# Third mixer: a half projection ahead of the scores, exponents of the first levels within attention's end, carried states after the levels

## The chip, the cores and the metric

The kernel runs on one core of a Trainium2 chip. Its time is the device time of one execution in microseconds (us). TensorE (PE) multiplies matrices, VectorE (DVE) and ScalarE (ACT) do elementwise work, SyncE (SP) issues the transfers from HBM. Each engine works through its own list of instructions in order and waits on semaphores that the others count up.

## The reference

Two transformer blocks in float32 on 256 rows of width 1024, three mixers and three expert layers in all. The change lies in the mixer of the second block, the third of the program. It makes one projection of 5400 columns, from which two branches work:

```
h = rmsnorm(x, attn_norm);  proj = h @ w_in
nsa_q, nsa_kv, nsa_gate, hg_q, hg_f, hg_i, hg_g, merge = split(proj)
# branch 1: attention, 8 heads, three branches (compressed, selected, window), gated sum
o = gate0 * softmax(q k_cmp) v_cmp + gate1 * softmax(q k_sel) v_sel + gate2 * softmax(q k_win) v_win
# branch 2: recurrence with a decay per key, chunks of 64 rows
bcum = cumsum(log_f)                       # in the chunk
o_inter = (qc * exp(bcum)) @ state
attn[t, s] = sum_k qc[t,k] kc[s,k] exp(bcum[t,k] - bcum[s,k])     for s <= t
o_intra = attn @ vc
state = exp(b_last) * state + (kc * exp(b_last - bcum)).T @ vc
mixed = sigmoid(merge) * (o_nsa @ w_br_nsa, norm(o_hg) * silu(hg_g) @ w_br_hg);  x = x + mixed @ w_out
x = x + experts(rmsnorm(x, ffn_norm))
```

## The kernel before

The third mixer is `second_mixer_stage`. The projection's 5400 columns are cut into 11 blocks of up to 512 columns (`IN_2`); the weights of a block come from HBM into one of three slots (`ring`). For each block TensorE makes two results of 128 rows, in PSUM banks 0 and 1, and ScalarE's `keep(n, t)` copies a result to SBUF, which frees its bank. Blocks 0 to 4 run first. The other six are cut into 24 half projections of 8 matmuls in the trace (`QUARTERS`, numbered 0 to 23: block 5 + i // 4, rows (i // 2) % 2, half i % 2), which TensorE puts between the steps of the two branches, so that it has work while the others answer. A first half waits for the slot's weights and for the keep of the block before in the same bank, a second half for nothing.

Attention runs over 12 units (two tiles of 128 rows, two groups of heads, three branches). TensorE's loop holds four stages: in step n it makes the output of unit n - 3, turns the probabilities of unit n - 2, scores unit n and runs a half projection. VectorE scales a score and takes its maximum (`scale`), ScalarE takes the exponentials, VectorE normalises, TensorE turns, ScalarE copies the turned probabilities, TensorE makes the output, and VectorE keeps the outputs of three units together (`keep_output`). The scores lie in PSUM banks 2 and 3. In these banks the sums of decays stood before, so the scores wait for `exped`, ScalarE's exponentials of the sums.

The recurrence's pairs of rows within a chunk are made in six levels (`LEVELS`, distances 32 to 1) and a diagonal. For a level VectorE subtracts sums (`exponents`, counted in `asked`), ScalarE takes the exponential (`level_exp`), VectorE multiplies keys and queries by it (`factors`, `split`), TensorE compares them (`compare`, banks 2 and 3 or 4 and 5 in turn), and VectorE adds the masked result up (`collect`, `added_up`). TensorE runs a half projection behind each comparison. The updates of the state for three chunks are 24 matmuls in the trace, into banks 6, 7 and 5; they wait for the last kept output. `carry` makes the states from them on VectorE (`St`). When everything is collected (`ready`), TensorE makes the recurrent outputs from the pairs and the states.

Behind that come the two branch projections, the mix and the output projection. SP's queue holds, in this order, the ring's loads, the norm weights, the router and the expert weights; the norm weights wait for the mixed rows (`mix_ready`).

Of the kernel before, what the change touches and what calls it, by code (L numbers as in the profile page):

```python
# [7 lines left out]
ALU = mybir.AluOpType  # L8
# [3 lines left out]
P = 128  # L12
# [15 lines left out]
CHUNKS = TOK // CHUNK  # L28
# [12 lines left out]
class Stage:  # L41
# [7 lines left out]
    def sem(self, name):  # L49
        self.sems.append(self.nc.alloc_semaphore(name=f"{self.name}_{name}"))  # L50
        return self.sems[-1]
# [1652 lines left out]
HG_HEADS, HG_K, HG_V = 4, 128, 128  # L1704
# [504 lines left out]
def second_mixer_stage(nc, ring, done, x, h, hT, w, opening, norm_w, consts, arena, psum, banks, plan, final_norm, store):  # L2209
# [23 lines left out]
    dec = arena.take([HG_HEADS, CHUNKS])  # L2233
    St = arena.take([CHUNKS - 1, HG_HEADS, HG_V])
# [15 lines left out]
    A, tmp = PT[:, 0], PT[:, 1]  # L2250
# [24 lines left out]
    upd, asked, level_exp, split, level, added_up, ready, hg_outs = (  # L2275
        sem(n) for n in ("upd", "asked", "level_exp", "split", "level", "collected", "ready", "hg_outs"))
# [8 lines left out]
    UNITS = [(t, s, branch) for t in range(TILES) for s in range(2) for branch in range(3)]  # L2285
# [9 lines left out]
    QUARTERS = [(n, t, part) for n in range(5, BLOCKS) for t in range(TILES) for part in range(2)]  # L2295

    with nc.Block() as block:
# [31 lines left out]
        def _(pe):  # L2329
            def project(n, t, part=None):  # L2330

                lo, hi_ = (0, DC) if part is None else (part * 4, part * 4 + 4)
                width = IN_2[n][1] - IN_2[n][0]
                if lo == 0:
                    ring.wait(pe, n)
                    if n:
                        pe.wait_ge(kept[t], n)
                for k in range(lo, hi_):
                    m = nc.tensor.matmul(banks[t][:, 0:width], hT[:, k, t * P:(t + 1) * P], ring.tile(n, DC, width)[:, k, :],  # L2339
                                         start=(k == 0), stop=(k == DC - 1))  # L2340
                if hi_ == DC:
                    m.then_inc(made[t], 1)
# [82 lines left out]
            def turn_unit(u):  # L2425

                nk, t, s, branch = keys_of(u)
                nkt, wd = -(-nk // P), min(P, nk)
                pe.wait_ge(normed, u + 1)
                if u:  # L2430
                    pe.wait_ge(pt_copied, u)
                for i in range(4):
                    for kt in range(nkt):
                        m = nc.tensor.transpose(T[0:wd, i * nkt + kt, :], L[:, u % 2, i, kt * P:kt * P + wd], ident[:, :])  # L2434
                m.then_inc(turned, 1)

            def output_unit(u):

                nk, t, s, branch = keys_of(u)
                nkt, wd, group = -(-nk // P), min(P, nk), u // 3  # L2440
                pe.wait_ge(pt_copied, u + 1)
                if u == 0:
                    pe.wait_ge(hq_copied, 2)
                if branch == 0 and group >= 2:
                    pe.wait_ge(o_kept, group - 1)
                for i in range(2):
                    for kt in range(nkt):
                        for j in range(2):
                            v = vc[:, s, :] if branch == 0 else kv[:, kt, 1 + 2 * branch, s, :]
                            m = nc.tensor.matmul(banks[6 + group % 2][64 * j:64 * j + 64, i * P:(i + 1) * P], v,  # L2450
                                                 PT[0:wd, u % 2, (j * 2 + i) * nkt + kt, :], start=(branch == 0 and i == 0),
                                                 stop=(branch == 2 and kt == nkt - 1), skip_group_check=True)
                m.then_inc(outs, 1)

            pe.wait_ge(exped, 1)
            for n in range(len(UNITS) + 3):
                if n >= 3:
                    output_unit(n - 3)
                if 2 <= n < len(UNITS) + 2:
                    turn_unit(n - 2)  # L2460
                if n < len(UNITS):
                    score(n)
                project(*QUARTERS[n])
            project(*QUARTERS[len(UNITS) + 3])

            pe.wait_ge(decayed, 1)
            pe.wait_ge(o_kept, 4)
# [88 lines left out]
        def _(act):  # L2556
            def keep(n, t):

                a, z = IN_2[n]
                act.wait_ge(made[t], n + 1)  # L2560
                nc.scalar.activation(pr[:, t, a:z], banks[t][:, 0:z - a], ACT.Copy, scale=open_root[:, t:t + 1]).then_inc(kept[t], 1)
# [62 lines left out]
                if n >= 2 and n % 2 == 0:  # L2624
                    keep(*QUARTERS[n - 1][0:2])
            keep(*QUARTERS[13][0:2])
            keep(*QUARTERS[15][0:2])
            for n in range(len(LEVELS)):
                act.wait_ge(asked, n + 1)
                nc.scalar.activation(ex[:, n % 2], ex[:, n % 2], ACT.Exp).then_inc(level_exp, 1)  # L2630
                if n >= 2 and n % 2 == 0:
                    keep(*QUARTERS[16 + n - 1][0:2])
            for i in (21, 23):
# [23 lines left out]
        def _(dve):  # L2657
            link = Chain(dve, step)
# [122 lines left out]
            def keep_output(group):  # L2781

                t, s = group // 2, group % 2
                dve.wait_ge(outs, 3 * group + 3)
                nc.vector.tensor_copy(oT[:, 2 * s:2 * s + 2, t * P:(t + 1) * P],
                                      banks[6 + group % 2][:, 0:2 * P].rearrange("p (i n) -> p i n", i=2)).then_inc(o_kept, 1)

            for n in range(len(UNITS) + 3):
                if n < len(UNITS):
                    scale(n)  # L2790
                if 1 <= n < len(UNITS) + 1:
                    normalise(n - 1)
                if n >= 3 and (n - 3) % 3 == 2:
                    keep_output((n - 3) // 3)

            def halves(ap, m):
                v4 = ap.rearrange("p (n two m) -> p n two m", two=2, m=m)
                return v4[:, :, 0, :], v4[:, :, 1, :]

            def exponents(n):  # L2800
                m = LEVELS[n]
                (b0, b1), (e0, e1) = halves(flat(b), m), halves(ex[:, n % 2], m)
                r = b0[:, :, m - 1:m].to_broadcast([P, HG_HEADS * TOK // (2 * m), m])
                nc.vector.tensor_tensor(e0, r, b0, ALU.subtract)
                link(nc.vector.tensor_tensor(e1, b1, r, ALU.subtract))
                dve.sem_inc(asked, 1)

            def factors(n):
                m = LEVELS[n]
                e0, e1 = halves(ex[:, n % 2], m)  # L2810
                dve.wait_ge(level_exp, n + 1)
                nc.vector.tensor_tensor(halves(kl[:, n % 2], m)[0], halves(flat(hkT), m)[0], e0, ALU.mult)
                link(nc.vector.tensor_tensor(halves(ql[:, n % 2], m)[1], halves(flat(hqT), m)[1], e1, ALU.mult))
                dve.sem_inc(split, 1)

            def collect(n):

                dve.wait_ge(level, n + 1)
                mask = levels[:, n * P:(n + 1) * P].unsqueeze(1).to_broadcast([P, 4, P])
                dst = tmp if n else A  # L2820
                for i in range(2):
                    r = nc.vector.tensor_tensor(dst[:, 4 * i:4 * i + 4, :],
                                                banks[2 + 2 * (n % 2) + i].rearrange("p (u k) -> p u k", u=4), mask, ALU.mult)
                link(r)
                dve.sem_inc(added_up, 1)
                if n:
                    link(nc.vector.tensor_tensor(A, A, tmp, ALU.add))

            def carry():

                dve.wait_ge(upd, 1)
                for c in range(CHUNKS - 1):
                    u3 = banks[(6, 7, 5)[c]].rearrange("p (h v) -> p h v", h=HG_HEADS)
                    if c == 0:
                        link(nc.vector.tensor_copy(St[:, 0], u3))
                    else:
                        link(nc.vector.tensor_tensor(St[:, c], St[:, c - 1], dec[:, :, c:c + 1].to_broadcast([P, HG_HEADS, HG_V]), ALU.mult))
                        link(nc.vector.tensor_tensor(St[:, c], u3, St[:, c], ALU.add))

            last = len(LEVELS)  # L2840
            exponents(0)
            for n in range(last + 2):
                if n + 1 < last:
                    exponents(n + 1)
                if n < last:
                    factors(n)
                if n == 0:
                    carry()
                if n:
                    collect(n - 1)  # L2850
            dve.sem_inc(ready, 1)

            dve.wait_ge(row_landed, 32)
# [1313 lines left out]
```

## Time and profile before

| | |
|---|---|
| median of 3 runs | 2080.59 us (2079.81 to 2084.55) |
| the profiled execution | 2080.71 us, its span 2078.9 us |
| mean granted clock of TensorE | 0.986 |
| TensorE busy, whole span | 1921.3 us (92%) |
| VectorE, ScalarE busy | 553.4 us (27%), 366.9 us (18%) |

The span runs from the first to the last instruction; all times of rows are counted from its start. The third mixer lies between about 1319 and 1599 us, the experts behind it. A matmul of float32 operands stands in the trace as two instructions, so a half projection of four matmuls in the list of instructions is a group of 8.

### The profile page before, as it was taken

The page shows a single profiled execution, that of the slowest core. Times are in us where ns is not written, and L with a number is a line of the kernel's source. Part 1 is how long each engine was busy: PE and PEld are TensorE (multiplying, and loading weights), DVE is VectorE, ACT ScalarE, POOL GpSimd, SP SyncE. Part 2 cuts the span into 40 slices and gives each one's busy share as a digit, 9 for nine tenths or more (in the row PEclk, how much of TensorE's full clock was granted, in tenths as well). Part 3 has the DMA queues.
Part 4 walks back from the last instruction along what each step waited for, and adds up shares of the span by engine and source line. Part 5 has one row for each costly group of instructions (what it writes and reads, how often), then busy time and mean ns, then how long its engine had stood idle before and what let it go on. Part 6 is the DMA issues. An engine that isn't in the chain of part 4 may idle for free. (4 is left out here: it accounts for less than half of the span.)

```text
span 2078.9 us, 28524 instructions
## 1 busy us (share of the span) xinstructions
PE 1921.3 (92%) x11326; PEld 996.5 (48%) x11326; DVE 553.4 (27%) x1284; ACT 366.9 (18%) x823; POOL 3.1 (0%) x7
## 2 busy tenths in 40 slices
PE   6899999988898899999989988999999999998887
PEld 3443555544444345555544444454555555544443
DVE  1244422211212233522221212324553311111112
ACT  1232300000000232310000000224222211111111
POOL 0000000000000000000000000000000000000000
PEclk8999999999999999999999999999999999999999
DMA  9968899999999875799999999742237899999996
GB/s 336 306 213 321 366 425 424 426 424 427 424 426 408 298 263 198 314 424 422 426 424 427 424 427 423 229 146 98 82 113 304 372 425 424 426 424 426 425 427 279
DMA packets 128785, 727.28 MB, mean 350 GB/s; under 512 B 19279, under 2 KB 25658, under 8 KB 79562
## 3 DMA queue, kind: packets, MB, share of 16 engines
q1 hardware_dynamic: 125712, 724.62, 86.2%
q10 hardware_dynamic: 3002, 1.64, 0.5%
q8 instruction: 53, 0.87, 0.2%
q14 instruction: 18, 0.15, 0.0%
HBM read 724.39 MB, written 1.84 MB: 349 GB/s over the span
## 5 line engine op out<-in xcount | busy, mean ns | idle before, releaser
L296 PE MATMUL psum<-arena,norm_w 128*64 128x256 f32 x6144 | 702.0, 382 | 51.9 <-DMA arena<-in_moe_w_dram 31.8
L296 PEld LDWEIGHTS psum<-arena,norm_w 128*64 128x64 f32 x6144 | 435.0, 137 | 317.6 <-issue 56.2
L327 PE MATMUL psum<-arena,hT 128*64 128x512 f32 x1536 | 351.3, 599 | 34.0 <-DMA arena<-in_moe_w_dram 21.5
L403 DVE TENSOR_TENSOR hT<-psum,arena 64x512 f32<-64x512 f32 x128 | 88.1, 689 | 521.1 <-PE psum L327 520.2
L327 PEld LDWEIGHTS psum<-arena,hT 128*64 128x64 f32 x1536 | 107.8, 137 | 243.9 <-issue 220.9
L486 ACT ACTIVATE hT<-psum 128x256 f32<-128x256 f32 x96 | 36.8, 383 | 1005.9 <-PE psum L296 1005.9
L347 PE MATMUL psum<-hT 128*128 128x512 f32 x384 | 177.6, 605 | 7.7 <-DVE hT L403 6.0
L2339 PE MATMUL psum<-arena,hT 128*128 128x512 f32 (+1 forms) x352 | 153.1, 584 | 0.5 <-DVE hT L2690 0.5
L347 PEld LDWEIGHTS psum<-hT 128*128 128x128 f32 x384 | 69.0, 189 | 97.9 <-issue 85.0
L727 DVE COPY hT<-psum 128x256 f32<-128x256 f32 x96 | 40.8, 425 | 263.3 <-PE psum L315 263.3
L2339 PEld LDWEIGHTS psum<-arena,hT 128*128 128x128 f32 x352 | 65.1, 192 | 68.0 <-issue 65.3
L399 DVE COPY hT<-psum 64x512 f32<-64x512 f32 x32 | 22.2, 694 | 259.1 <-PE psum L327 259.1
L477 ACT COPY norm_w<-arena 128x256 f32 x192 | 78.6, 409 | 70.1 <-issue 70.0
L3656 PE MATMUL psum<-arena,hT 128*128 128x512 f32 x192 | 85.2, 597 | 0.0
L3068 PE MATMUL psum<-arena,hT 128*128 128x512 f32 (+1 forms) x160 | 66.6, 571 | 1.6 <-PEq L984 1.6
L3656 PEld LDWEIGHTS psum<-arena,hT 128*128 128x128 f32 x192 | 35.8, 191 | 44.5 <-issue 44.5
L725 DVE TENSOR_TENSOR hT<-hT,psum 128x256 f32<-128x256 f32 x96 | 40.5, 422 | 32.6 <-ACT hT L486 29.8
L3068 PEld LDWEIGHTS psum<-arena,hT 128*128 128x128 f32 x160 | 30.5, 195 | 33.7 <-issue 32.3
L653 DVE TENSOR_SCALAR arena<-const_iota,arena 128x32 f32<-128x32 f32 x204 | 46.6, 296 | 0.1
L315 PE MATMUL psum<-const_ident,hT 128*128 128x128 f32 x192 | 43.3, 307 | 1.7 <-DVE hT L725 1.7
L315 PEld LDWEIGHTS psum<-const_ident,hT 128*128 128x128 f32 x192 | 30.4, 203 | 21.2 <-issue 18.7
L399 ACT COPY hT<-psum 64x512 f32<-64x512 f32 x32 | 18.5, 578 | 118.1 <-PE psum L327 118.1
(419 smaller groups left out, 1230.1 us busy)
## 6 DMA issues: line engine op xcount, KB each, us to landing
arena<-in_moe_w_dram SPq DMA_DIRECT2D x192, 2048.0 KB, 36.3
arena<-in_w_gate_dram SPq DMA_DIRECT2D x32, 2048.0 KB, 32.4
arena<-in_w_up_dram SPq DMA_DIRECT2D x32, 2048.0 KB, 33.3
arena<-in_w_down_dram SPq DMA_DIRECT2D x32, 2048.0 KB, 30.9
arena<-in_ada_w_dram SPq DMA_DIRECT2D x24, 2048.0 KB, 15.3
arena<-in_w_in_dram SPq DMA_DIRECT2D x10, 2048.0 KB, 8.3
arena<-in_odd_w_in_dram SPq DMA_DIRECT2D x6, 2048.0 KB, 9.6
arena<-in_even_w_in_dram SPq DMA_DIRECT2D x4, 2048.0 KB, 18.4
```

Source lines behind the costliest of these rows:

```text
L296: m = nc.tensor.matmul(out[64 * half:64 * half + 64, :], xw[:, u, c, :], w[:, c, half * HALF:(half + 1) * HALF], start=(c == 0), stop=(c = ...
L315: m = nc.tensor.transpose(HT[:, c, :], hm[:, c::2], ident[:, :])
L327: m = nc.tensor.matmul(bank_Y[64 * half:64 * half + 64, :], hTs[:, k % 2, (k // 2) * 64:(k // 2) * 64 + 64], experts.slots[slot][2][:, k, ...
L347: nc.tensor.matmul(bank_acc[2 * t + half][:, :], selT[:, t, :], y[:, half, :], start=False, stop=False, skip_group_check=True).then_inc(sc ...
L399: return eng_copy(y[BLOCK * u:BLOCK * (u + 1), half, :], bank_Y[64 * half:64 * half + 64, :])
L403: return nc.vector.tensor_tensor(y[BLOCK * u:BLOCK * (u + 1), half, :], bank_Y[rows, :], gate2[rows, half * 512:half * 512 + 512], ALU.mult)
L477: m = nc.scalar.copy(xw[:, u, :, t * SEATS:(t + 1) * SEATS], sorted_x[:, :, t, bass.ds(start, SEATS)])
L653: m = nc.vector.tensor_scalar(selw[:, t, at:at + SEATS], iota[:, 0:SEATS], slots[:, t, bass.ds(g, 1)], comb[:, t, bass.ds(g, 1)], ALU.is_e ...
L727: nc.vector.tensor_copy(hTs, HT).then_inc(hT_copied, 1)
L2339: m = nc.tensor.matmul(banks[t][:, 0:width], hT[:, k, t * P:(t + 1) * P], ring.tile(n, DC, width)[:, k, :], start=(k == 0), stop=(k == DC ...
L3068: m = nc.tensor.matmul(side_bank("P", n, t)[:, 0:width], hT[:, k, t * P:(t + 1) * P], blocks.tile(("P", n))[:, k, :], start=(k == 0), stop ...
L3656: m = nc.tensor.matmul(side_bank("P", n, t), hT[:, c, t * P:(t + 1) * P], ring.tile(n, DC, 512)[:, c, :], start=(c == 0), stop=(c == DC - 1))
```

## The change

TensorE runs half projection 0 ahead of the wait for `exped`, and each step of attention's loop then runs the next one; one half instead of two stands behind the last output. VectorE's loop no longer keeps the last output group at its end: `exponents(0)`, `exponents(1)` and `factors(0)` come first, then the last `keep_output`. The states are no longer made in one go behind level 0: `free_last_update` copies the update in bank 5, which level 1 will use, into the place of the last state, and `carry` makes the states ahead of the last collection. It needs one instruction more. ScalarE's last keep of attention's projections, half 15, moves behind the second exponential of the levels.

```
-            for n in range(len(UNITS) + 3):
...
+            project(*QUARTERS[0])
             pe.wait_ge(exped, 1)
             for n in range(len(UNITS) + 3):
...
-                project(*QUARTERS[n])
-            project(*QUARTERS[len(UNITS) + 3])
+                project(*QUARTERS[n + 1])
...
             keep(*QUARTERS[13][0:2])
-            keep(*QUARTERS[15][0:2])
             for n in range(len(LEVELS)):
                 act.wait_ge(asked, n + 1)
                 nc.scalar.activation(ex[:, n % 2], ex[:, n % 2], ACT.Exp).then_inc(level_exp, 1)
+                if n == 1:
+                    keep(*QUARTERS[15][0:2])
...
-            for n in range(len(UNITS) + 3):
+            for n in range(len(UNITS) + 1):
...
-                if 1 <= n < len(UNITS) + 1:
+                if n:
                     normalise(n - 1)
                 if n >= 3 and (n - 3) % 3 == 2:
                     keep_output((n - 3) // 3)
...
+            def update(c):
+                return banks[(6, 7, 5)[c]].rearrange("p (h v) -> p h v", h=HG_HEADS)
+
+            def free_last_update():
+
+                dve.wait_ge(upd, 1)
+                link(nc.vector.tensor_copy(St[:, 2], update(2)))
+
             def carry():
 
-                dve.wait_ge(upd, 1)
-                for c in range(CHUNKS - 1):
...
+                decayed_by = lambda c: dec[:, :, c:c + 1].to_broadcast([P, HG_HEADS, HG_V])
+                moved = tmp[:, 0:HG_HEADS, :]
+                link(nc.vector.tensor_copy(St[:, 0], update(0)))
+                link(nc.vector.tensor_tensor(St[:, 1], St[:, 0], decayed_by(1), ALU.mult))
+                link(nc.vector.tensor_tensor(St[:, 1], update(1), St[:, 1], ALU.add))
+                link(nc.vector.tensor_tensor(moved, St[:, 1], decayed_by(2), ALU.mult))
+                link(nc.vector.tensor_tensor(St[:, 2], St[:, 2], moved, ALU.add))
 
             last = len(LEVELS)
             exponents(0)
-            for n in range(last + 2):
+            exponents(1)
+            factors(0)
+            keep_output(len(UNITS) // 3 - 1)
+            for n in range(1, last + 2):
                 if n + 1 < last:
                     exponents(n + 1)
+                if n == 1:
+                    free_last_update()
                 if n < last:
                     factors(n)
-                if n == 0:
+                collect(n - 1)
+                if n == last:
                     carry()
-                if n:
-                    collect(n - 1)
             dve.sem_inc(ready, 1)
```

TensorE at the start of attention, before: the turned queries (L2348), the scores of units 0 to 2 (L2421), half projections (L2339), the turned probabilities (L2434).

```order
421 L2348 MATMUL psum<-const_ident,arena 128x128 x8
422 L2421 MATMUL psum<-arena 128x15 x4
423 L2339 MATMUL psum<-arena,hT 128x512 x4
424 L2421 MATMUL psum<-arena 128x128 x4
425 L2339 MATMUL psum<-arena,hT 128x512 x4
426 L2434 MATMUL psum<-const_ident,h 15x128 x4
427 L2421 MATMUL psum<-arena 128x128 x4
```

The same place of the changed kernel:

```order
421 L2348 MATMUL psum<-const_ident,arena 128x128 x8
422 L2339 MATMUL psum<-arena,hT 128x512 x4
423 L2421 MATMUL psum<-arena 128x15 x4
424 L2339 MATMUL psum<-arena,hT 128x512 x4
425 L2421 MATMUL psum<-arena 128x128 x4
426 L2339 MATMUL psum<-arena,hT 128x512 x4
427 L2434 MATMUL psum<-const_ident,h 15x128 x4
428 L2421 MATMUL psum<-arena 128x128 x4
```

A half projection now stands between the turned queries and the first scores, and each later one is one place earlier against the scores.

TensorE from the end of attention to level 1, before: outputs (L2450), half projections (L2339), the updates (L2471), the comparisons (L2484).

```order
470 L2339 MATMUL psum<-arena,hT 128x512 x4
471 L2450 MATMUL psum<-arena 64x128 x8
472 L2339 MATMUL psum<-arena,hT 128x512 x8
473 L2471 MATMUL psum<-arena 128x128 x12
474 L2484 MATMUL psum<-arena 128x128 x8
475 L2339 MATMUL psum<-arena,hT 128x512 x4
476 L2484 MATMUL psum<-arena 128x128 x8
```

The same place of the changed kernel:

```order
471 L2339 MATMUL psum<-arena,hT 128x512 x4
472 L2450 MATMUL psum<-arena 64x128 x8
473 L2339 MATMUL psum<-arena,hT 128x512 x4
474 L2471 MATMUL psum<-arena 128x128 x12
475 L2484 MATMUL psum<-arena 128x128 x8
476 L2339 MATMUL psum<-arena,hT 128x512 x4
477 L2484 MATMUL psum<-arena 128x128 x8
```

One half projection of the two between the last output and the updates is gone.

VectorE behind the last normalised unit, before: the last kept output (L2785), the exponents of levels 0 and 1 (L2804, L2805), the factors of level 0 (L2812, L2813), the five instructions of the states (L2835 to L2838), the exponents of level 2.

```order
485 L2785 COPY arena<-psum 128x2x128
486 L2804 TENSOR_TENSOR arena<-arena 128x16x32
487 L2805 TENSOR_TENSOR arena<-arena 128x16x32
488 L2804 TENSOR_TENSOR arena<-arena 128x32x16
489 L2805 TENSOR_TENSOR arena<-arena 128x32x16
490 L2812 TENSOR_TENSOR arena<-arena 128x16x32
491 L2813 TENSOR_TENSOR arena<-arena 128x16x32
492 L2835 COPY arena<-psum 128x512
493 L2837 TENSOR_TENSOR arena<-arena 128x512
494 L2838 TENSOR_TENSOR arena<-psum,arena 128x512
495 L2837 TENSOR_TENSOR arena<-arena 128x512
496 L2838 TENSOR_TENSOR arena<-psum,arena 128x512
```

The same place of the changed kernel, whose lines are numbered one higher (the kept output is L2786, the copy of the last update L2836):

```order
485 L2805 TENSOR_TENSOR arena<-arena 128x16x32
486 L2806 TENSOR_TENSOR arena<-arena 128x16x32
487 L2805 TENSOR_TENSOR arena<-arena 128x32x16
488 L2806 TENSOR_TENSOR arena<-arena 128x32x16
489 L2813 TENSOR_TENSOR arena<-arena 128x16x32
490 L2814 TENSOR_TENSOR arena<-arena 128x16x32
491 L2786 COPY arena<-psum 128x2x128
492 L2805 TENSOR_TENSOR arena<-arena 128x64x8
493 L2806 TENSOR_TENSOR arena<-arena 128x64x8
494 L2836 COPY arena<-psum 128x512
495 L2813 TENSOR_TENSOR arena<-arena 128x32x16
496 L2814 TENSOR_TENSOR arena<-arena 128x32x16
```

The kept output has moved behind the first factors, and of the states only one copy stands ahead of the factors of level 1; the other five instructions are rows 522 to 526, ahead of the last collection.

## Rows read from the trace of the kernel before

**Rows 1.** Busy time by stretch: length, then PE, PEld, DVE, ACT, POOL, clock, DMA, GB/s.

```profile
1400.00:1489.00 89.00, 86.74 (x431) 44.75 (x430) 35.87 (x75) 37.27 (x125) 0.00 (x0) 1.00 0.27 95
...
1640.00:1645.00 5.00, 2.97 (x16) 1.51 (x14) 1.12 (x2) 2.22 (x5) 0.00 (x0) 0.76 1.00 426
```

**Rows 2.** Waits of TensorE, 1400 to 1560 us: total, times, longest.

```profile
PE psum L2421 <- ACT arena L2603: 2.3, 1, 2.3
PE psum L2484 <- DVEq L2814: 1.9, 2, 1.0
```

**Rows 3.** TensorE in order of time, start of attention: start, duration, work, [idle before].

```profile
1401.60 1.04 PE L2348 MATMUL psum<-const_ident,arena 128*128 128x128 f32 x8
1404.90 0.62 PE L2421 MATMUL psum<-arena 64*128 64x15 f32 x8 [2.26 <-ACT arena L2603]
```

**Rows 4.** TensorE in order of time, attention to the recurrent outputs.

```profile
1453.47 3.70 PE L2339 MATMUL psum<-arena,hT 128*128 128x512 f32 x8
...
1481.65 7.13 PE L2339 MATMUL psum<-arena,hT 128*128 128x512 f32 x16
1488.71 2.26 PE L2471 MATMUL psum<-arena 64*128 64x128 f32 x24
1491.89 2.05 PE L2484 MATMUL psum<-arena 128*128 128x128 f32 x16 [0.92 <-DVEq L2814]
1493.78 3.60 PE L2339 MATMUL psum<-arena,hT 128*128 128x512 f32 x8
1498.41 2.05 PE L2484 MATMUL psum<-arena 128*128 128x128 f32 x16 [1.03 <-DVEq L2814]
1500.29 3.60 PE L2339 MATMUL psum<-arena,hT 128*128 128x512 f32 x8
1503.73 1.95 PE L2484 MATMUL psum<-arena 128*128 128x128 f32 x16
1505.51 3.60 PE L2339 MATMUL psum<-arena,hT 128*128 128x512 f32 x8
...
1533.26 0.38 PE L2495 MATMUL psum<-arena 128*128 128x128 f32 x2
```

**Rows 5.** VectorE in order of time, last kept output and levels.

```profile
1481.77 0.43 DVE L2785 COPY arena<-psum 128x256 f32<-128x256 f32 x1 [8.92 <-PE psum L2450]
...
1491.93 0.69 DVE L2835 COPY arena<-psum 128x512 f32<-128x512 f32 x1
...
1495.56 0.69 DVE L2804 TENSOR_TENSOR arena<-arena 128x512 f32<-128x512 f32 x1
...
1497.00 0.69 DVE L2812 TENSOR_TENSOR arena<-arena 128x512 f32<-128x512 f32 x1
...
1505.45 0.69 DVE L2804 TENSOR_TENSOR arena<-arena 128x512 f32<-128x512 f32 x1
...
1511.04 0.69 DVE L2804 TENSOR_TENSOR arena<-arena 128x512 f32<-128x512 f32 x1
```

**Rows 6.** ScalarE in order of time: a keep, the last copied probabilities, the first levels.

```profile
1452.30 0.67 ACT L2561 ACTIVATE arena<-psum,norm_sums 128x512 f32<-128x512 f32 x1
...
1477.30 1.01 ACT L2616 COPY arena<-psum 128x1024 f32<-128x1024 f32 x1 [3.88 <-PE psum L2434]
...
1488.82 0.69 ACT L2561 ACTIVATE arena<-psum,norm_sums 128x512 f32<-128x512 f32 x1 [7.40 <-PE psum L2339]
1489.41 1.99 ACT L2630 ACTIVATE arena<-arena 128x1024 f32<-128x1024 f32 x2
```

**Rows 7.** The ring's loads (L2156), and SP's wait for the mixed rows (L2885).

```profile
DMA to landing us min/median/max: 7.7/8.0/9.1
...
SPq L948 <- DVEq L2885: 16.3, 1, 16.3
```

**Rows 8.** TensorE in order of time, one expert step early and one late.

```profile
1642.54 5.36 PE L296 MATMUL psum<-arena,norm_w 128*64 128x256 f32 x32 [2.03 <-ACT norm_w L477]
...
1930.88 3.67 PE L296 MATMUL psum<-arena,norm_w 128*64 128x256 f32 x32 [0.79 <-DMA arena<-in_w_up_dram]
```

More of the change, by code:

```diff
@@ L2827, in collect @@
                     link(nc.vector.tensor_tensor(A, A, tmp, ALU.add))
-            def carry():
-                dve.wait_ge(upd, 1)
-                for c in range(CHUNKS - 1):
[L2833 to L2838, printed above, removed]
+            def update(c):
[3 more added lines that the diff above has]
+                link(nc.vector.tensor_copy(St[:, 2], update(2)))
+            def carry():
+                decayed_by = lambda c: dec[:, :, c:c + 1].to_broadcast([P, HG_HEADS, HG_V])
[5 more added lines that the diff above has]
+                link(nc.vector.tensor_tensor(St[:, 2], St[:, 2], moved, ALU.add))
             last = len(LEVELS)
             exponents(0)
-            for n in range(last + 2):
+            exponents(1)
+            factors(0)
+            keep_output(len(UNITS) // 3 - 1)
+            for n in range(1, last + 2):
                 if n + 1 < last:
                     exponents(n + 1)
+                if n == 1:
+                    free_last_update()
                 if n < last:
                     factors(n)
-                if n == 0:
+                collect(n - 1)
+                if n == last:
                     carry()
-                if n:
-                    collect(n - 1)
             dve.sem_inc(ready, 1)
```

## The prediction

> **What bounds the kernel now.** The change lies in one stage, the third mixer, so I read that stretch alone. First the busy time by stretch: from 1400 to 1489 us TensorE is busy 86.74 of 89 us at a granted clock of 1.00 [rows 1]. Then the waits of TensorE from 1400 to 1560 us: only two names count, ScalarE's last exponential of the decays (2.3 us, once) and VectorE's factors of the levels (1.9 us in two waits) [rows 2]. So TensorE sets the time here, and all a reordering can win is these three pauses. Then the engines in order of time, to see what each pause waits for.
>
> TensorE ends its transposes and stands 2.26 us until the scores may overwrite the banks that ScalarE reads [rows 3]. At the other end of attention it runs two half projections in a row (from 1481.65), the 24 update matmuls (1488.71), pauses 0.92 us, compares level 0 (1491.89), projects (1493.78), pauses 1.03 us, compares level 1 (1498.41) [rows 4]. VectorE had nothing to do for 8.92 us before it kept the last output at 1481.77 [rows 5]; ScalarE had nothing for 7.40 us and started the first two exponentials of the levels only at 1489.41, behind the keep of a projection that TensorE had just ended [rows 6]. After that keep VectorE spends 1491.93 to 1495.56 on the carried states, ahead of the factors of level 1 [rows 5]. So the chain that delays levels 0 and 1 is keep, exponentials, factors, states: late by order, not by work.
>
> An end shown for a TensorE group is modelled: a half projection is shown busy 3.60 us, yet the group behind it starts 3.44 us after it (1500.29 to 1503.73) [rows 4]. An idle time behind a group is therefore shown 0.16 us too small.
>
> **The change part by part.** *Half projection first.* It needs its weights, a bank and nothing of ScalarE's exponentials. Its bank was already freed, since TensorE's transposes ahead of it wait for the same keeps. Its weights are asked for when block 2 is through, two blocks (four times 2 x 3.44 us) ahead, and a load lands in 9.1 us at the most [rows 7], so they are there. It starts at 1401.60 + 1.04 - 0.16 = 1402.48 [rows 3] and takes 3.53 us, half of the 7.06 between 1481.65 and 1488.71 [rows 4]. The first scores come at 1406.01 instead of 1404.90: attention moves 1.11 us later. In exchange only one half follows the last output, so the updates start at 1488.71 + 1.11 - 3.53 = 1486.29: **2.42 us won**.
>
> What it may cost: six projections in attention now stand one score earlier than the keep that frees their bank. The narrowest case: that keep ends on ScalarE at 1452.30 + 0.67 = 1452.97 [rows 6], and the projection that will then wait for it stands where one starts now at 1453.47 [rows 4]. Margin 0.50 us; both sides hang on the same scores, so both move by 1.11. I take 0; if the margin fails by d, it costs d.
>
> *First exponents within attention's end.* ScalarE's copy of the last probabilities moves from 1477.30 to 1478.41 and ends at 1479.42; the keep behind it no longer has to wait, its projection being one place earlier; 0.6 us later the exponential of level 0 starts, and two take 1.99 us [rows 6]: done at 1481.0 and 1482.0. VectorE's four subtractions (1.44 us a pair, 1495.56 to 1497.00 [rows 5]) fit into its 8.92 us of idleness. Factors of level 0 are done at 1482.5. The last output, now behind them, is kept at 1483.3 (TensorE ends it near 1482.8). The updates wait for that keep: margin 3.0 us to 1486.29. The keep that stood ahead of the exponentials now stands behind the second one; the third exponential waits behind it until 1487.0, when nobody needs it yet. Level 0 is compared right behind the updates: 0.92 + 0.16 won, and the comparison itself takes 1.78 instead of 1.89 us from start to start [rows 4]: **1.19 us won**.
>
> *States late.* VectorE waits for the updates (end near 1488.5), copies one bank (0.69 us), then makes the factors of level 1: done at 1490.7. TensorE wants them behind the next projection, at 1486.29 + 2.10 + 1.78 + 3.44 = 1493.61: margin 2.9 us. The pause is gone: 4.63 becomes 3.44 us (1493.78 to 1498.41 against 1500.29 to 1503.73), and the comparison again 1.78 for 1.88: **1.29 us won**. One VectorE instruction is added (six for the states, before five in 3.63 us [rows 5], about 0.73 us), at a place where it waits anyway.
>
> *Levels 2 to 5.* Each costs VectorE 5.59 us (1505.45 to 1511.04 [rows 5]) but TensorE only 1.78 + 3.44 = 5.22, so VectorE loses 0.37 us a level, and ScalarE's exponentials of levels 3 and 5 stand behind keeps that wait for TensorE. Walking it through with the durations above, the factors are ready 3.8, 1.9, 1.6 and 1.9 us ahead of levels 2 to 5. The states then take 3.63 us between the last two collections, and the sum is ready at 1525.5 against 1528.4: margin 2.9.
>
> *Sum*: 2.42 + 1.19 + 1.29 = **4.90 us**, so the outputs of the recurrence start at 1528.36 instead of 1533.26 [rows 4]. No DMA is added. SP's ring of weights follows TensorE's counts, and what comes behind (norm weights, router, first expert weights) waits in SP's queue 16.3 us for the mixed rows that VectorE makes from the projections' end [rows 7]; experts' loads and matmuls move together. The profiled execution took 2080.71 us (span 2078.9 and 1.8 around it), 0.12 above the median of the runs shown, 2080.59. 2080.71 - 4.90 = **2075.8**. Bounds of the sum: the idle times as shown, without the 0.16s and the shorter comparisons, are 2.26 + 0.92 + 1.03 = 4.21 (2076.5); more than 4.90 isn't there to win.
>
> **The clock.** After a stretch with pauses the clock falls: from 1640 to 1645 us the mean grant is 0.76, between the levels of 1.2 and 2.4 GHz [rows 1], behind a pause of 2.03 us, and 32 matmuls take 5.36 us where the same 32 take 3.67 later [rows 8], 1.69 more. The pause of 2.26 us at 1402 cost nothing of this kind. The Trainium skill, "TensorE: Matmul & The Clock Gate", section "What's actually happening", says that the gate judges activity in windows that run free of the program. By that rule a program 4.9 us earlier may lose or gain such a stretch further down, 1.7 us either way; the mean clock shown above neither confirms nor excludes it.
>
> **The rivals.**
> 1. *Only half of it works* (2.42 at attention's start, or the 2.48 of the levels): about 2078.2. For it: the two ends depend on different engines, and the 0.50 us at a bank is thin. Against: the other margins are 1.6 us and more.
> 2. *The shift costs a stretch of clock*: 4.90 - 1.7 = 3.2, 2077.5. For: 5.36 against 3.67 [rows 8], at a place that comes after the change. Against: it can as well go the other way (2074.1).
> 3. *The gain doesn't reach the end*: if the experts' weights were fetched regardless of the mixer, the end would stay: 2080.6. Against: SP's wait of 16.3 us shows them behind the mixer [rows 7].
> 4. *Slower: VectorE becomes the bound of the levels.* Place: the factors of levels 1 to 5 behind the wait for the updates. At 5.59 against 5.22 us a level it can't catch up what it loses. It begins to cost once VectorE is 1.6 us later than worked out, and outweighs the 4.90 from 6.5 us on; at 8 us it would be 2080.7 + 1.5 = 2082.2. For: the wait is new and all factors queue behind it. Against: it is 8.9 us of idleness that is filled with work taken from this very stretch.
>
> **How the numbers follow.** My forecast (all three pauses gone, everything behind moves along) gets 0.62; rival 1 0.14, rival 2 0.12, rival 3 0.06, rival 4 0.06. About 0.2%, 4.2 us, is what a measurement of this kernel tells from no change. The forecast lies 0.7 us beyond that: faster 0.62. Rivals 1 to 3 lie within it: 0.32. Slower: 0.06. The range reaches from the clock won (2074.0) over rivals 2 and 1 to 2078.5 and leaves out rivals 3 and 4.
>
> **What would show it.** In the profile of the changed kernel: no pause ahead of the first scores, which start about 1406.0; updates at about 1486.3; no pause ahead of the comparisons; recurrent outputs at about 1528.4; the first exponential of the levels on ScalarE near 1480; VectorE's only long wait there the one for the updates. What would make it wrong: a pause of TensorE before a projection in attention (bank), one before levels 3 to 5 (VectorE late), one before the updates (last output kept late), or the right 4.9 us at 1528 and a different gain at the end (clock).

## The result, and the profile after

| | median | lowest to highest | runs |
|---|---|---|---|
| before | 2079.81 us | 2075.5 to 2084.55 | 7 |
| changed | 2072.93 us | 2070.3 to 2076.2 | 7 |

The ratio is 0.9971, with a 95% interval of 0.9958 to 0.9984: 6.0 us less, anything from 3.3 to 8.7 (the two medians are 6.9 apart). The forecast of a gain (4.90 us, faster) came true; the time lies 1.1 us below the stated range of 2074.0 to 2078.5. The profiled execution took 2070.30 us, its span is 2068.5, 10.4 less than the span before.

First the place of the change. TensorE in order of time (start, duration, work, idle before), the rows that answer to [rows 3] and [rows 4]:

```profile
1397.67 1.04 PE L2348 MATMUL psum<-const_ident,arena 128*128 128x128 f32 x8
1398.54 3.60 PE L2339 MATMUL psum<-arena,hT 128*128 128x512 f32 x8
1402.07 0.62 PE L2421 MATMUL psum<-arena 64*128 64x15 f32 x8
...
1478.82 3.70 PE L2339 MATMUL psum<-arena,hT 128*128 128x512 f32 x8
1482.45 2.26 PE L2471 MATMUL psum<-arena 64*128 64x128 f32 x24
1484.65 2.05 PE L2484 MATMUL psum<-arena 128*128 128x128 f32 x16
1486.54 3.60 PE L2339 MATMUL psum<-arena,hT 128*128 128x512 f32 x8
1489.97 1.95 PE L2484 MATMUL psum<-arena 128*128 128x128 f32 x16
...
1524.73 0.38 PE L2495 MATMUL psum<-arena 128*128 128x128 f32 x2
```

No row has an idle time any more. Of the waits of TensorE from 1400 to 1560 us [rows 2] one small one is listed, behind the recurrent outputs, which the kernel before has too:

```profile
PE psum L2526 <- ACT arena L2648: 0.3, 1, 0.3
```

Call the distance from the turned queries to the first recurrent output the stretch: 1533.26 - 1401.60 = 131.66 us before [rows 3, 4], 1524.73 - 1397.67 = 127.06 now. The change wins **4.60 us** here. Of the 10.4 us between the two spans, 5.8 arose elsewhere: the turned queries themselves come 3.93 us earlier, ahead of all that was changed (in the two later profiles of the changed kernel they come at 1400.15 and 1404.96 us, so this isn't its doing), and 1.87 us come behind the stretch.

VectorE and ScalarE, the rows that answer to [rows 5] and [rows 6]:

```profile
1477.05 0.69 DVE L2813 TENSOR_TENSOR arena<-arena 128x512 f32<-128x512 f32 x1 [4.38 <-ACT arena L2629]
1477.66 0.69 DVE L2814 TENSOR_TENSOR arena<-arena 128x512 f32<-128x512 f32 x1
1478.94 0.42 DVE L2786 COPY arena<-psum 128x256 f32<-128x256 f32 x1 [0.60 <-PE psum L2450]
...
1484.76 0.69 DVE L2836 COPY arena<-psum 128x512 f32<-128x512 f32 x1 [4.19 <-PE psum L2471]
1485.48 0.69 DVE L2813 TENSOR_TENSOR arena<-arena 128x512 f32<-128x512 f32 x1
1486.09 0.68 DVE L2814 TENSOR_TENSOR arena<-arena 128x512 f32<-128x512 f32 x1
```

```profile
1449.47 0.67 ACT L2561 ACTIVATE arena<-psum,norm_sums 128x512 f32<-128x512 f32 x1
...
1475.38 0.69 ACT L2561 ACTIVATE arena<-psum,norm_sums 128x512 f32<-128x512 f32 x1
1475.96 2.00 ACT L2629 ACTIVATE arena<-arena 128x1024 f32<-128x1024 f32 x2
1482.56 0.69 ACT L2561 ACTIVATE arena<-psum,norm_sums 128x512 f32<-128x512 f32 x1 [4.60 <-PE psum L2339]
```

The exponentials of levels 0 and 1 run at 1475.96, before the last half projection has even started, and the keep that stood ahead of them now waits alone, at 1482.56. The factors of level 1 end at 1486.77, 3.2 us ahead of the comparison at 1489.97.

### The profile page after: what moved, and what is told of

Read it like the earlier page. It is cut to its first block and busy times, and to the rows that moved or that the text cites. A ratio compares the mean times of both kernels' runs of the same rounds, so it can differ in the third digit from the quotient of the medians.

```text
span 2068.5 us, 28526 instructions
## 1 busy us (share of the span) xinstructions
PE 1913.1 (92%) x11326; PEld 992.0 (48%) x11326; DVE 553.9 (27%) x1285; ACT 366.8 (18%) x823; POOL 3.1 (0%) x7
## 5 line engine op out<-in xcount | busy, mean ns | idle before, releaser
L2339 PE MATMUL psum<-arena,hT 128*128 128x512 f32 (+1 forms) x352 | 154.1, 587 | 0.5 <-DVE hT L2691 0.5
L2339 PEld LDWEIGHTS psum<-arena,hT 128*128 128x128 f32 x352 | 65.3, 193 | 68.0 <-issue 65.3
```

## Two theories, and experiments on the order

Theory A: the change wins 4.6 us in its stretch, and all else that differs between two profiles is TensorE's clock, which falls at other places in each execution. Theory B: where the clock falls belongs to the program's place in time, and the change, by moving everything behind it forward, has won such places for good. Rivals C, D and E doubt the parts of the change.

**Each part alone.** The half projection without the rest, then the rest without the half projection:

```
# half_only: the kernel before, with on TensorE
+            project(*QUARTERS[0])
             pe.wait_ge(exped, 1)
...
-                project(*QUARTERS[n])
-            project(*QUARTERS[len(UNITS) + 3])
+                project(*QUARTERS[n + 1])
# levels_only: the changed kernel with these lines of TensorE as before
```

> Only the half projection ahead of the scores; VectorE and ScalarE as before. Theory A: the pause of 2.26 us is gone, the pauses of 0.92 and 1.03 us ahead of levels 0 and 1 stay, the stretch takes 129.3 us (2.3 less than before), the time 2.3 us less, ratio 0.9989. Rival C (the two parts need each other: the exponentials of the levels come as late after the updates as before, or later, since the updates now come 2.3 us earlier): the pauses grow by what was won, the stretch stays at 131.7.

> Only the exponents, the kept output, the keep and the states in their new order; TensorE's order as before. Theory A: the pause of 2.26 us stays, those of 0.92 and 1.03 us are gone, the stretch takes 129.4 us, the time 2.3 us less, ratio 0.9989. Rival C: one of the two pauses stays, and the stretch is between 130.4 and 131.7.

TensorE in half_only, then in levels_only:

```profile
1401.84 1.04 PE L2348 MATMUL psum<-const_ident,arena 128*128 128x128 f32 x8
1402.72 3.60 PE L2339 MATMUL psum<-arena,hT 128*128 128x512 f32 x8
...
1489.81 2.05 PE L2484 MATMUL psum<-arena 128*128 128x128 f32 x16 [0.91 <-DVEq L2814]
...
1496.31 2.05 PE L2484 MATMUL psum<-arena 128*128 128x128 f32 x16 [1.02 <-DVEq L2814]
...
1531.17 0.38 PE L2495 MATMUL psum<-arena 128*128 128x128 f32 x2
```

```profile
1401.53 1.04 PE L2348 MATMUL psum<-const_ident,arena 128*128 128x128 f32 x8
1404.83 0.62 PE L2421 MATMUL psum<-arena 64*128 64x15 f32 x8 [2.26 <-ACT arena L2603]
...
1490.84 2.05 PE L2484 MATMUL psum<-arena 128*128 128x128 f32 x16
...
1496.16 1.95 PE L2484 MATMUL psum<-arena 128*128 128x128 f32 x16
...
1530.92 0.38 PE L2495 MATMUL psum<-arena 128*128 128x128 f32 x2
```

Each leaves exactly the pauses of the other part. The stretch takes 129.33 and 129.39 us: 2.33 and 2.27 us won, together 4.60. The parts are independent; rival C falls. The ratios are 0.9993 (0.9981 to 1.0005) and 0.9991 (0.9980 to 1.0003): by times alone neither could be told from no change.

**The keep back ahead of the exponentials.**

```
             keep(*QUARTERS[13][0:2])
+            keep(*QUARTERS[15][0:2])
             for n in range(len(LEVELS)):
...
-                if n == 1:
-                    keep(*QUARTERS[15][0:2])
```

> The changed kernel, but with ScalarE's keep of half 15 ahead of the exponentials, where it was. By the order: the first exponential waits for the last half projection, the factors of level 0 and the last kept output behind them come 1.4 and 1.8 us later, and the updates wait for it: a pause of 3.6 us ahead of the updates, the stretch 130.7 us. Rival E (VectorE's order alone did it): no pause, 127.1 us.

TensorE, then VectorE, then the busy time and clock of the stretch behind it (length, PE, PEld, DVE, ACT, POOL, clock, DMA, GB/s):

```profile
1493.11 4.09 PE L2471 MATMUL psum<-arena 64*128 64x128 f32 x24 [3.71 <-DVE arena L2785]
1497.12 2.92 PE L2484 MATMUL psum<-arena 128*128 128x128 f32 x16
1499.88 3.60 PE L2339 MATMUL psum<-arena,hT 128*128 128x512 f32 x8
```

```profile
1491.10 0.69 DVE L2812 TENSOR_TENSOR arena<-arena 128x512 f32<-128x512 f32 x1 [11.56 <-ACT arena L2630]
```

```profile
1489.00:1500.00 11.00, 7.29 (x42) 6.70 (x42) 4.90 (x8) 3.63 (x4) 0.00 (x0) 0.69 0.51 192
```

The pause is 3.71 us, as worked out (3.6): without this one line moved, the whole second part is lost, and rival E falls. That the line would win the part by itself, with VectorE's order as before, no run shows. The stretch takes 133.53 us (1404.54 to 1538.07), not 130.7: the clock fell in the pause (0.69), and the 24 updates took 4.01 us from start to start instead of 2.20, the comparison behind them 2.76 instead of 1.89. That is 2.7 us more, and the stretch is 1.9 us longer than in the kernel before; the single time was 2083.77 us. A pause of TensorE can cost more than its length.

**The states early again.**

```
                 if n == 1:
                     free_last_update()
+                    carry()
...
-                if n == last:
-                    carry()
```

> The changed kernel, but with the states made in one go ahead of the factors of level 1, as before the change (2.9 us more of VectorE there). Walking through with the durations of the trace: factors of level 1 ready 0.1 us ahead of TensorE, of levels 3 and 4 0.7 and 0.3 us ahead, so no pause and the stretch stays at 127.1 us: the late states win nothing once the exponents are early. Rival D (the states are what delays level 1): the pause of 1.0 us is back, the stretch 128.2 us or more.

```profile
1494.40 2.05 PE L2484 MATMUL psum<-arena 128*128 128x128 f32 x16 [0.38 <-DVEq L2815]
```

That row of TensorE is the comparison of level 1. The pause is back at 0.38 us, and the stretch is 127.70 (1401.56 to 1529.26; the single time was 2074.71 us): with the exponentials early, the late states are worth 0.6 us. The expectation of no pause missed: it worked with 2.9 us of VectorE's work where the five instructions take 3.63. Rival D, the whole pause of 1.0 us back, falls: the states alone account for 0.38 of it, and the rest went once the exponentials came early.

## Experiments on the rest of the difference

**Both kernels again.**

> The kernel before, unchanged, to see how much one execution differs from the next. Theory A (the change wins 4.6 us in its own stretch, 131.66 to 127.06 us from the turned queries to the first recurrent output, and all else that differs between the two profiles is TensorE's clock, which falls at other places in each execution): ratio 1.000 within 0.1%, the stretch again 131.7 us, but the 1319 us ahead of the third mixer differ by 1 to 3 us from 1319.1, and the stretches of low clock are not the same ones (10.2 us long in sum at 1600 to 1650 us before need not be there). Theory B (the places of low clock belong to the program and the change shifts them): the falls near 1605 and 1642 us are there again.

> The changed kernel, unchanged. Theory A: the stretch again 127.1 us, and falls of the clock behind the mixer, near 1597 and 1634 us, in some executions, so that this profile need not be free of them; ratio 0.9978 (4.6 us) within 0.1%. Theory B: no fall near 1597 and 1634 us, and a ratio of 0.9965 to 0.9971 again (6 to 7 us).

The kernel before against itself gave 1.0013 (1.0001 to 1.0024), outside the 0.1% that theory A allowed; the changed kernel again gave 0.9972 (0.9960 to 0.9984), inside theory A's band and next to theory B's. The unchanged kernel's 34 runs beside these went from 2074.26 to 2086.5 us: single times of one program spread by 12 us, and even an interval from many runs moved by 0.13%. In the profiles the stretches are 131.65 and 127.06, equal to the first ones within 0.01 us. What moves is around them. The two falls of the clock behind the mixer in the first profile were not both there again: in before_again the group behind the pause at 1640 us runs at full clock (3.67 us, not 5.36), and one fall lies at the gather of the experts' rows (5.53 us for a group that takes 3.98 at full clock). In after_again the group at 1636.30 us has the fall that theory B excluded.

Three looks more at the kernel before and one at the changed one:

> The kernel before, one profile more. In both its profiles so far the clock falls a last time some 17 us ahead of the end (a group of 16 matmuls takes 5.35 us instead of 3.65), in the eight profiles of the other kernels it never does; from the gather of the experts to the end that makes 466.4 and 467.7 us against 464.5 to 465.1. Theory A (a draw of each execution): it is missing in at least one of three further profiles. Theory B (it belongs to where this program stands in time): it is there in all three.

> The kernel before, a second profile more. Theory A: the last fall of the clock is missing in at least one of the three looks; theory B: it is there in all three, and 1.7 to 2.5 us of the measured difference come from it.

> The kernel before, a third profile more, with the same expectation: theory A, the last fall is missing in at least one of the three looks; theory B, it is in all three.

> The changed kernel, one profile more. Under both theories the stretch from the turned queries to the first recurrent output takes 127.06 us. Theory B: no fall of the clock 17 us ahead of the end, 464.7 us from the gather on; theory A: it can be there.

The same group near the end, in before_look1, before_look2 and after_look1:

```profile
2065.27 3.65 PE L327 MATMUL psum<-arena,hT 128*64 128x512 f32 x16 [1.01 <-ACT hT L399]
```

```profile
2062.20 5.35 PE L327 MATMUL psum<-arena,hT 128*64 128x512 f32 x16 [1.01 <-ACT hT L399]
```

```profile
2061.54 5.35 PE L327 MATMUL psum<-arena,hT 128*64 128x512 f32 x16 [1.01 <-ACT hT L399]
```

The last fall is missing in the first and the third look (3.65 us there too) and present in the changed kernel's. It is a draw, new in each execution: theory B falls at this place. In the first pair of profiles it was there before (5.35) and not after (3.65), which is 1.70 of the 1.87 us behind the stretch. The single times of the looks are 2082.68, 2081.30 and 2081.16 us for the kernel before and 2080.50 for the changed one, whose mixer begins at 1324.9 us, the latest of all: one execution of each doesn't show the change. before_look3 showed something better. TensorE in it, then its clock:

```profile
1400.50 1.04 PE L2348 MATMUL psum<-const_ident,arena 128*128 128x128 f32 x8
1403.80 1.04 PE L2421 MATMUL psum<-arena 64*128 64x15 f32 x8 [2.26 <-ACT arena L2603]
1404.77 6.58 PE L2339 MATMUL psum<-arena,hT 128*128 128x512 f32 x8
1411.28 0.71 PE L2421 MATMUL psum<-arena 64*128 64x128 f32 x8
```

```profile
1400.00:1410.00 10.00, 7.74 (x24) 4.05 (x23) 3.06 (x5) 5.28 (x16) 0.00 (x0) 0.69 0.46 176
```

Here the clock did fall behind the pause of 2.26 us that the change removes: the scores take 0.97 us from start to start instead of 0.55, the half projection 6.51 instead of 3.63, and the stretch is 134.96 us, 3.31 longer. Six profiles have this pause (five of the kernel before, levels_only), one of them this fall. At one in six it adds 0.55 us to what the change wins on the average, a rate that six draws leave very uncertain.

**Everything behind put back in time, without a pause.**

```
             pe.wait_ge(ready, 1)
+            for k in range(5):
+                nc.tensor.matmul(banks[4], flat(hkT)[:, 0:P], flat(hqT)[:, 0:512], start=True, stop=True)
+            nc.tensor.matmul(banks[4][:, 0:P], flat(hkT)[:, 0:P], flat(hqT)[:, 0:P], start=True, stop=True)
```

> The changed kernel with six more matmuls ahead of the recurrent outputs (five of 128x512, one of 128x128, results unused), which put everything behind back to where it was before the change, about 4.5 us later, without a pause. Theory A (the change wins 4.6 us in its stretch; what the measured difference has beyond that is TensorE's clock, drawn anew in each execution): the stretch 131.6 us, the time 4.5 us above the changed kernel, ratio to before 0.999 to 1.000, mean clock no lower than the changed kernel's. Theory B (the program's place in time decides where the clock falls): the whole 6 us are lost, ratio 1.000 or more, mean clock back near 0.988.

The stretch took 131.57 us (1401.67 to 1533.24), as before the change; the ratio is 0.9986 (0.9974 to 0.9999), the median 2077.28 us beside 2080.27, the mean clock of its runs 0.9885, that of the kernel before beside it 0.9885 as well. Theory B had a ratio of 1.000 or more and a clock near 0.988: the clock came, the time lies 2.9 us lower, with an interval that all but touches 1.000. Theory A had 0.999 to 1.000 and a clock no lower than the changed kernel's 0.9895: the ratio lies just below that, and the forecast for the clock failed. Where 2.9 us come from at the same stretch and the same mean clock stays open. This run decides for neither theory.

**The clock as a term of its own.** Every run lists its mean clock. A straight line through 88 runs (the changed kernel's seven of the first result and all of the set of before_again), with one level for each kernel, gives 1.08 us for each 0.001 of clock, and leaves 2.1 us of spread. At equal clock (0.988) the levels are:

| kernel | runs | mean clock | mean time | at 0.988 |
|---|---|---|---|---|
| before | 34 | 0.9886 | 2079.14 | 2079.8 |
| before_again | 12 | 0.9870 | 2080.66 | 2079.6 |
| half_only | 12 | 0.9878 | 2077.13 | 2077.0 |
| levels_only | 12 | 0.9880 | 2076.91 | 2076.9 |
| changed | 7 | 0.9896 | 2073.02 | 2074.7 |
| after_again | 11 | 0.9895 | 2073.16 | 2074.7 |

At equal clock the two parts are worth 2.8 and 2.9 us and both 5.1, in line with 2.33, 2.27 and 4.60 of the stretch. What the changed kernel's times have beyond that goes with its higher mean clock. Whether that higher mean is chance, beyond the removed pause, stays open: this is a fit, not an intervention. It is also less firm than the table looks. With the 32 runs of the set of shifted_back, on another chip, the same line puts the kernel before there at 2081.4, shifted_back at 2078.8 and compress_mixed (below) at 2075.1: at equal clock one and the same kernel lies 1.6 us apart in the two sets, and two kernels of nearly the same stretch 2.7. Nor is all the rest the clock: before_look1 took 2082.68 us at a mean of 0.990, before_again's profiled execution 2079.14 at 0.989. So theory A is shown for the 4.6 us of the stretch and for single falls, not for all else.

**A pause and a fall that every execution has.** In each profile so far TensorE stops between the small matmuls of the compressed keys, and the projection behind them is slow. The changed kernel:

```profile
1355.27 2.63 PE L2378 MATMUL psum<-arena 64*15 64x64 f32 x173
1359.35 2.35 PE L2378 MATMUL psum<-arena 64*15 64x64 f32 x83 [1.45 <-issue]
1361.63 9.49 PE L2339 MATMUL psum<-arena,hT 128*128 128x512 f32 x16
```

```profile
1355.00:1371.00 16.00, 14.55 (x275) 8.62 (x274) 3.11 (x19) 1.78 (x2) 0.00 (x0) 0.79 0.38 133
```

The experiment puts that projection between them:

```
+            ring.wait(pe, 3)
+            pe.wait_ge(kept[0], 3)
             for l in range(CMP_LEN):
...
-            project(3, 0)
...
+                if l % 4 == 3:
+                    k = l // 4
+                    m = nc.tensor.matmul(banks[0][:, 0:HW], hT[:, k, 0:P], ring.tile(3, DC, HW)[:, k, :],
+                                         start=(k == 0), stop=(k == DC - 1))
+            m.then_inc(made[0], 1)
```

> The changed kernel with the first eight matmuls of projection block 3 put between the 128 small matmuls of the compressed keys, one behind every 16, since every execution so far shows a pause of 1.4 to 2.9 us and a fall of the clock there. Theory A' (the pause and the clock's fall come from the run of small matmuls): both go, the part of the mixer from its first transposes to the turned queries takes 77 to 79 us instead of 79.6 to 82.8, the time is 3 to 4 us below the changed kernel, ratio 0.995 to 0.996. Rival: the small matmuls cost the same wherever they stand, or the later end of the compressed keys makes a new pause ahead of their transposes: the part takes 80 us or more, ratio 0.997.

```profile
1355.50 0.64 PE L2380 MATMUL psum<-arena 64*15 64x64 f32 x32
1356.07 1.12 PE L2386 MATMUL psum<-arena,hT 128*128 128x512 f32 x2
...
1367.43 1.12 PE L2386 MATMUL psum<-arena,hT 128*128 128x512 f32 x2
```

```profile
1355.00:1369.00 14.00, 14.00 (x281) 6.94 (x280) 2.61 (x17) 2.18 (x3) 0.00 (x0) 1.00 0.43 153
```

Pause and fall are gone; whether the fall comes from the pause or from the small matmuls themselves, the run doesn't separate. From the mixer's first transposes to the turned queries it takes 78.92 us, where the other profiles had 79.6 to 82.8 (the changed kernel 81.71, 79.64 and 80.03). The ratio to before is 0.9955 (0.9940 to 0.9969), median 2070.77 us beside 2080.27: the fastest version here, faster than before clear of noise. Against the changed kernel the gain is shown by the rows, not by the times, whose intervals overlap: 3 to 4 us were forecast, and the medians, taken in different sets (2072.93 and 2072.80 there), are 2 us apart.

## Why the prediction was right and wrong

*The three pauses.* Right: all three are gone, and nothing waits in their place. The margins, as forecast and as measured: the narrow keep 0.50 us and 0.50 (1450.14 against a projection at 1450.64), the updates 3.0 and 3.1, factors of level 1 2.9 and 3.2.

*The sum.* 4.90 was 4.60. Three intervals were sized from neighbours that don't have the same work ahead of them: the last half projection took 3.63 us, not half of 7.06; the updates 2.20, not 2.10; the comparison behind them 1.89 even without a pause, not 1.78. The lower bound of 4.21, idle times alone, and "more than 4.90 isn't there to win" both held for the rows at full clock. As a bound on the time the second is too narrow: in before_look3 the pause of 2.26 us cost 3.31 us on top, and a kernel without the pause is without that too.

*The clock, and with it the range.* This step failed: "1.7 us either way", one stretch lost or won behind the change, from which the range's lower end of 2074.0 came. The runs showed more draws than one. The stretch ahead of the change, the same instructions in every kernel, ended with the mixer's first transpose at 1316.0 to 1324.9 us. The fall near the end cost 1.7 us or nothing. "The pause of 2.26 us at 1402 cost nothing of this kind" was read from one execution; in another the same pause cost 3.3 us more. I made the sum against one profiled execution, 2080.71 us, and gave it the range of one draw, where single runs of the kernel before go from 2074.26 to 2086.5.

How the 2.9 us between 2075.8 and 2072.93 divide: 0.9 is the base, since the seven runs have the median 2079.81 and not 2080.71. From there 6.9 us were won, 4.6 in the stretch, 0.3 less than summed, and 2.3 outside it, more than the 1.7 allowed for. Ill luck of seven runs doesn't explain that: the eleven of after_again have the median 2072.80, below the range again. Of the 2.3 us an estimated 0.55 is the removed pause's share of falls, from one fall in six profiles; the cause of the rest stays open. The prediction had named this outcome as a sign of being wrong: about the right gain at the recurrent outputs, another at the end.

*The place that was named.* Rival 2 priced the fall at 1642 us [rows 8] at 1.69 us of the kernel's time, and the prediction put it down to the pause of 2.03 us ahead of it. The same group in the changed kernel, in after and in after_again:

```profile
1633.82 3.67 PE L296 MATMUL psum<-arena,norm_w 128*64 128x256 f32 x32 [2.03 <-ACT norm_w L477]
```

```profile
1636.30 5.36 PE L296 MATMUL psum<-arena,norm_w 128*64 128x256 f32 x32 [2.03 <-ACT norm_w L477]
```

The same pause stands in both, and the clock fell behind one of them. At the end the fall costs nothing: from the recurrent outputs to the end of the span it is 543.80 us in after and 543.81 in after_again. How it is lost on the way shows between before, with the fall, and after. The gather of the experts' rows begins at 1612.55 before and at 1603.82 after, and two later groups of TensorE stand so, first before, then after:

```profile
1662.97 1.55 PE L347 MATMUL psum<-hT 128*128 128x512 f32 x3
...
1845.75 2.84 PE L347 MATMUL psum<-hT 128*128 128x512 f32 x6
```

```profile
1652.55 1.98 PE L347 MATMUL psum<-hT 128*128 128x512 f32 x4
...
1837.17 2.41 PE L347 MATMUL psum<-hT 128*128 128x512 f32 x5
```

From the gather it is 50.42 us to the first of them before and 48.73 after: the fall's 1.69 us are there. To the second it is 233.20 and 233.35: they are gone. Between the two groups TensorE waits 3.3 us for expert weights in after and 1.9 in before: the wait for weights was shorter by most of what the fall took. A fall 30 us earlier did reach the end. In before_look1 it lies at the gather:

```profile
1614.28 5.53 PE L289 MATMUL psum<-hT,h 128*128 128x256 f32 x16 [0.36 <-DVE hT L664]
```

The group takes 3.98 us at full clock. From there to the end before_look1 needs 466.6 us, and it lacks the fall near the end; the profiles with neither of these two falls need 464.6 to 465.1. In the same way before_again, with both, needs 467.7, and before, with the last one and that at 1642, 466.4. So a price of that size holds at one place and not at the other. The Trainium skill, "TensorE: Matmul & The Clock Gate", section "What's actually happening", says that the gate's windows run free of the program; the looks, with falls at different places of one and the same program (at 1614 us in before_look1, at 1404 in before_look3, at 2062 in before_look2), agree.

*The other rivals.* The gain reached the end, so rival 3 falls: from the recurrent outputs to the experts' start it is 65.89 us in every profile, and to the end 543.80 in after where before_look3, a profile of the kernel before whose clock holds behind the mixer up to 2070 us, has 543.93. VectorE is not the bound (rival 4): the closest factors, those of level 4, came 1.7 us early, forecast 1.6.

## What to carry to other kernels

Where TensorE is busy throughout, count its pauses and ask of each which instruction stands in the way only by its place in an engine's list: here, with one keep left ahead of two exponentials, the whole second part was lost. Size a small gain on the stretch itself, which repeated to 0.01 us wherever the clock held, and not on whole times, which spread by 0.6%. And give a range from several executions of the unchanged kernel: one profile shows one draw of the clock, and a fall may be made up for later or reach the end, depending on where it lies.

## What was not expected of the hardware

A pause of 2.26 us was followed by a full clock in five profiles and by a fall of 3.31 us' cost in a sixth. A pause of 3.71 us, seen once, cost 2.7 us of clock on top. A run of 256 small matmuls stops TensorE for 1.0 to 3.1 us in the middle without any wait that the profile shows; with two large ones behind every 32 it didn't stop.
